# Last layer's second LayerNorm: tokens on the partitions, moments taken with bn_stats during the down stage

### Which function is being tuned?

```python
def layer_norm(x, g, b):
    xf = x.astype(jnp.float32)
    mu = xf.mean(-1, keepdims=True)
    var = jnp.square(xf - mu).mean(-1, keepdims=True)
    return ((xf - mu) * lax.rsqrt(var + LN_EPS) * g + b).astype(x.dtype)

for l in range(DEPTH):                 # DEPTH = 2, ALPHA = (2 * DEPTH) ** 0.25
    ...                                # attention, first norm
    f, cst = conv_ffn(xp, ...)         # gate, up, conv, gelu, then h @ w_down (2816 to 1024)
    xp = layer_norm(ALPHA * xp + f, ln2_g[l], ln2_b[l])
    ...                                # the same for xs
```

### Which lines change?

In the last layer the second norm is done with tokens on the partitions. While the down stage runs, the residual sum of tile o-1 is turned by three transposes (tokens 0 to 127, 128 to 255, and 256 to 319 with 64 unused columns) between the first and second unit of tile o; the turned tiles fill six banks (4, 5, 6 and 7, 1, 2), and the down stage's own tiles alternate between banks 3 and 0. VectorE takes `bn_stats` of each turned block. After the last tile: three `bn_aggr`, a root and a reciprocal of one column per token block, then normalising straight from the banks: VectorE for the prompt tokens (two passes of 128x512 for each of four pieces), ScalarE and GpSimd for the sample tokens. Gain and bias are loaded broadcast to all partitions during the stage. The shift, the squares, the sums and the mean matmuls of this norm are gone. The store order follows the pieces. Semaphore declarations and the six stores are left out below.

```diff
+        r_wide = gates[:].rearrange("p a b -> p (a b)").rearrange("p (k t) -> p k t", k=KC)
+        gamma = nc.alloc_sbuf_tensor_at("gamma", [P, DM], F32, offset=act0)
+        beta = nc.alloc_sbuf_tensor_at("beta", [P, DM], F32, offset=act0 + 4 * KC * TOK)
+        y_stats = sb("y_stats", [P, 3, KC, 6])
+        y_moments = sb("y_moments", [P, 3, 2])
+        y_rstd, y_bias = sb("y_rstd", [P, 3]), sb("y_bias", [P, 1])
...
-        Y_BANKS = bank[4:7] + bank[0:3]
+        Y_BANKS = [[bank[4], bank[5], bank[6]], [bank[7], bank[1], bank[2]]]
+        def y_tile(t, half):
+            return Y_BANKS[half][t][0:P if t < 2 else TS, :]
+        def y_out(t, half):
+            return y_rows[0:P if t < 2 else TS, t, half * DM // 2:(half + 1) * DM // 2]
+        def last_norm(l, norm):
+            return l == DEPTH - 1 and norm == 1
+        def tile_bank(l, tile):
+            if l == DEPTH - 1 and tile[0] == "down":
+                return bank[(3, 0)[tile[1] % 2]]
+            return bank[TILE[tile] % 4]
...
+                    if l == DEPTH - 1 and u == AT[("down", 3, 0)]:
+                        sp.wait_ge(unit_used, SLOTS + unit_n(l, AT[("up", FT - 1)] + 1))
+                        sp.dma_start(gamma[:], A["ln2_g"][l].rearrange("(a d) -> a d", a=1).to_broadcast([P, DM]))\
+                            .then_inc(affine_in, 16)
+                        sp.dma_start(beta[:], A["ln2_b"][l].rearrange("(a d) -> a d", a=1).to_broadcast([P, DM]))\
+                            .then_inc(affine_in, 16)
                     if UNITS[u] is None:
...
+            pool.wait_ge(affine_in, 32)
+            for half in range(2):
+                cols = slice(half * DM // 2, (half + 1) * DM // 2)
+                y = y_out(2, half)
+                pool.wait_ge(y_scaled, half + 1)
+                nc.gpsimd.tensor_tensor(y, y, gamma[0:TS, cols], ALU.mult).then_inc(y_weighed, 1)
+                pool.wait_ge(y_weighed, half + 1)
+                nc.gpsimd.tensor_tensor(y, y, beta[0:TS, cols], ALU.add).then_inc(y_done_pool, 1)
...
+                elif last_norm(l, i) and kind in ("shift", "norm"):
+                    pass
...
+            def turn_y(o):
+                l = DEPTH - 1
+                pe.wait_ge(r_ready, n(l, KC + o + 1, 2 * KC))
+                if o == 0:
+                    pe.wait_ge(tails_turned, n(l, 1, 1))
+                    pe.wait_ge(tail_copied, n(l, 2 * FT, 2 * FT))
+                    pe.wait_ge(h_ready, n(l, FT, FT))
+                elif o % (KC // 2):
+                    pe.wait_ge(y_measured, 3 * o)
+                c = o % (KC // 2) * P
+                for t in range(3):
+                    pe.transpose(Y_BANKS[o // (KC // 2)][t][:, c:c + P], r_wide[:, o, t * P:(t + 1) * P],
+                                 id32).then_inc(y_turned, 1)
...
+                    if l == DEPTH - 1 and UNITS[u] and UNITS[u][0] == "down" and UNITS[u][1] > 0 and UNITS[u][2] == 0:
+                        turn_y(UNITS[u][1] - 1)
+            turn_y(KC - 1)
...
+            def y_part():
+                for t in range(3):
+                    rows = slice(0, P if t < 2 else TS)
+                    act.wait_ge(y_moments_made, t + 1)
+                    sc.activation(y_rstd[rows, t:t + 1], y_moments[rows, t, 1:2], ACT.Sqrt,
+                                  bias=eps_t[rows, :]).then_inc(y_root, 1)
+                act.wait_ge(y_bias_made, 1)
+                for half in range(2):
+                    sc.activation(y_out(2, half), y_tile(2, half), ACT.Identity, bias=y_bias[0:TS, :],
+                                  scale=y_rstd[0:TS, 2:3]).then_inc(y_scaled, 1)
...
+            def y_measure(o):
+                for t in range(3):
+                    rows = slice(0, P if t < 2 else TS)
+                    dve.wait_ge(y_turned, 3 * o + t + 1)
+                    c = o % (KC // 2) * P
+                    ve.bn_stats(y_stats[rows, t, o, :], y_tile(t, o // (KC // 2))[:, c:c + P]).then_inc(y_measured, 1)
+            def y_part():
+                y_measure(KC - 1)
+                for t in range(3):
+                    rows = slice(0, P if t < 2 else TS)
+                    dve.wait_ge(y_measured, 3 * (KC - 1) + t + 1)
+                    ve.bn_aggr(y_moments[rows, t, :],
+                               y_stats[rows, t, :, :].rearrange("p o s -> p (o s)")).then_inc(y_moments_made, 1)
+                for t in (2, 0, 1):
+                    rows = slice(0, P if t < 2 else TS)
+                    dve.wait_ge(y_root, t + 1)
+                    ve.reciprocal(y_rstd[rows, t:t + 1], y_rstd[rows, t:t + 1]).then_inc(y_rstd_made, 1)
+                    if t == 2:
+                        dve.wait_ge(y_rstd_made, 1)
+                        ve.scalar_tensor_tensor(y_bias[rows, :], y_moments[rows, t, 0:1], -1.0, y_rstd[rows, t:t + 1],
+                                                ALU.mult, ALU.mult).then_inc(y_bias_made, 1)
+                dve.wait_ge(affine_in, 32)
+                dve.wait_ge(y_rstd_made, 3)
+                for t in range(2):
+                    for half in range(2):
+                        cols = slice(half * DM // 2, (half + 1) * DM // 2)
+                        ins = ve.scalar_tensor_tensor(y_out(t, half), y_tile(t, half), y_moments[:, t, 0:1],
+                                                      gamma[:, cols], ALU.subtract, ALU.mult)
+                        if half == 1:
+                            link(ins)
+                    for half in range(2):
+                        cols = slice(half * DM // 2, (half + 1) * DM // 2)
+                        ve.scalar_tensor_tensor(y_out(t, half), y_out(t, half), y_rstd[:, t:t + 1], beta[:, cols],
+                                                ALU.mult, ALU.add).then_inc(y_done, 1)
...
+                if last_norm(l, norm):
+                    b = tile_wait(l, (kind, o))
+                    ve.scalar_tensor_tensor(r_wide[:, o, 0:TOK], xT[:, o, :], ALPHA, b[:, 0:TOK], ALU.mult,
+                                            ALU.add).then_inc(r_ready, 1)
+                    return
...
+                    if l == DEPTH - 1 and UNITS[u] and UNITS[u][0] == "down" and UNITS[u][1] > 0 and UNITS[u][2] == 1:
+                        y_measure(UNITS[u][1] - 1)
```

More of the change, by code:

```diff
@@ L257, in build @@
         xT = sb("xT", [P, KC, TOK])
+        act0 = (nc.sbuf_base + 31) // 32 * 32
         act_hi = sb("act_hi", [P, KC, TOK], F32R)
@@ L375, in build @@
         tail_copied, tails_turned = sem("tail_copied"), sem("tails_turned")
-        y_ready, y_turned, y_copied = sem("y_ready"), sem("y_turned"), sem("y_copied")
-        y_copied_act, y_stored = sem("y_copied_act"), sem("y_stored")
+        y_turned, y_measured, y_moments_made = sem("y_turned"), sem("y_measured"), sem("y_moments_made")
+        y_root, y_rstd_made, y_bias_made = sem("y_root"), sem("y_rstd_made"), sem("y_bias_made")
+        y_scaled, y_weighed, affine_in = sem("y_scaled"), sem("y_weighed"), sem("affine_in")
+        y_done, y_done_pool, y_stored = sem("y_done"), sem("y_done_pool"), sem("y_stored")
         rows_free = sem("rows_free")
@@ L518, in _, with y_store @@
                         sp.dma_start(dst, columns(A[w], l, c0 + i * P)).then_inc(landed[slot], 16)
-            for half in range(2):
+            def y_store(t, half):
                 cols = slice(half * DM // 2, (half + 1) * DM // 2)
[L523 to L528, removed]
+                dst = y_prompt[0, t * P:(t + 1) * P, cols] if t < 2 else y_sample[0][:, cols]
+                sp.dma_start(dst, y_out(t, half)).then_inc(y_stored, 16)
+            sp.wait_ge(y_done, 1)
+            y_store(0, 0)
+            sp.wait_ge(y_done, 2)
+            y_store(0, 1)
+            sp.wait_ge(y_done_pool, 1)
+            y_store(2, 0)
+            sp.wait_ge(y_done, 3)
+            y_store(1, 0)
+            sp.wait_ge(y_done_pool, 2)
+            y_store(2, 1)
+            sp.wait_ge(y_done, 4)
+            y_store(1, 1)
             sp.wait_ge(y_stored, 96)
@@ L614, in claim_tile @@
                 at = TILE[tile]
-                if at >= 4:
+                if l == DEPTH - 1 and tile[0] == "down" and tile[1] >= 2:
+                    pe.wait_ge(*tile_released(l, ("down", tile[1] - 2)))
+                elif at >= 4:
                     pe.wait_ge(*tile_released(l, TILES[at - 4]))
-                return bank[at % 4]
+                return tile_bank(l, tile)
             def products(out, slot, n_chunks, hi, lo, k0, begin, end, ready=None, c0=0):
@@ L673, in unit @@
                     k0, k1 = DOWN_CHUNKS[c]
-                    out = claim_tile(l, ("down", i)) if c == 0 else bank[TILE[("down", i)] % 4]
+                    out = claim_tile(l, ("down", i)) if c == 0 else tile_bank(l, ("down", i))
                     mm = products(out[:, 0:TOK], slot, k1 - k0, h_hi, h_lo, k0, c == 0, c == 2, ready)
@@ L967, in after @@
                     h_part(l, FT - 1)
-                elif u in NORM_UNITS:
```

(19 more changed lines are left out.)

### What does the profiler show before the change?

How to read it: one execution, slowest core, us unless ns; L and a number is a source line. 1 busy time by engine, 2 the same in 40 slices (tenths; PEclk the granted TensorE clock), 3 DMA queues, 4 the chain that set the end, 5 groups by cost and what they waited for, 6 DMA issues and landing times.

```text
span 961.7 us, 16399 instructions
## 1 busy us (share of the span) xinstructions
PE 936.3 (97%) x6488; PEld 900.9 (94%) x6488; DVE 603.3 (63%) x1211; ACT 506.5 (53%) x962; POOL 22.0 (2%) x39
## 2 busy tenths in 40 slices
PE   7999999998999999999899999999989999999996
PEld 5989999998999999999898999999989999999993
DVE  4675654678866666545587664548778566664545
ACT  4864454435855565533397544544467555653323
POOL 2000000000000000000000000000000000000000
PEclk9999999999999999999999999999989999999996
DMA  9744434554465554545735444355526555545511
GB/s 271 187 130 134 116 91 126 149 145 122 125 178 146 153 154 136 157 141 157 170 89 137 120 129 120 84 151 151 154 75 177 160 147 152 155 126 159 151 50 55
DMA packets 257765, 132.92 MB, mean 138 GB/s; under 512 B 22454, under 2 KB 254906, under 8 KB 257562
## 3 DMA queue, kind: packets, MB, share of 16 engines
q1 hardware_dynamic: 255930, 126.79, 47.4%
q0 software_dynamic: 1760, 5.09, 1.5%
HBM read 127.42 MB, written 4.57 MB: 137 GB/s over the span
## 4 chain that ended last, share of the span: by engine, by line
PE 97%; DVE 2%; ACT 1%; DMA 0%; issue 0%; SPq 0%; DVEq 0%
PE bank L625 28%; PE bank L626 27%; PE bank L627 27%; PE bank L695 3%; PE bank L840 2%; PE bank L641 1%; PE bank L647 1%; PE bank L644 1%; DVE roped_b L1394 1%; PE bank L799 1%; PE bank L795 1%; PE bank L792 1%; PE bank L814 1%; PE bank L696 1%; DMA gates<-in_x_sample 0%; DVE gates L1387 0%
## 5 line engine op out<-in xcount | busy, mean ns | idle before, releaser
L625 PE MATMUL bank<-act_hi,w_hi 128*128 128x320 f32 x1312 | 411.6, 314 | 0.0
L626 PE MATMUL bank<-act_lo,w_hi 128*128 128x320 f32 x1312 | 405.4, 309 | 0.0
L627 PE MATMUL bank<-act_hi,w_lo 128*128 128x320 f32 x1312 | 405.4, 309 | 0.0
L1161 DVE TENSOR_TENSOR w_lo<-raw,w_hi 128x1024 fp32r<-128x1024 f32 (+1 forms) x236 | 283.8, 1203 | 108.7 <-ACT w_hi L908 108.1
L908 ACT CAST w_hi<-raw 128x1024 fp32r<-128x1024 f32 (+1 forms) x236 | 244.2, 1035 | 154.7 <-PE bank L627 146.9
L625 PEld LDWEIGHTS bank<-act_hi,w_hi 128*128 128x128 f32 x1312 | 246.4, 188 | 2.7 <-DVE w_lo L1161 0.3
L626 PEld LDWEIGHTS bank<-act_lo,w_hi 128*128 128x128 f32 x1312 | 246.4, 188 | 0.2
L627 PEld LDWEIGHTS bank<-act_hi,w_lo 128*128 128x128 f32 x1312 | 246.3, 188 | 0.0
L625 PE MATMUL bank<-h_hi,w_hi 128*128 128x320 f32 x352 | 109.4, 311 | 0.0
L627 PE MATMUL bank<-h_hi,w_lo 128*128 128x320 f32 x352 | 108.8, 309 | 0.0
L626 PE MATMUL bank<-h_lo,w_hi 128*128 128x320 f32 x352 | 108.8, 309 | 0.0
(11 more groups left out here) (197 smaller groups left out, 999.3 us busy)
## 6 DMA issues: line engine op xcount, KB each, us to landing
raw<-in_w_in SPq DMA_DIRECT2D x62, 512.0 KB, 3.9
raw<-in_w_gate SPq DMA_DIRECT2D x44, 512.0 KB, 3.8
raw<-in_w_up SPq DMA_DIRECT2D x44, 512.0 KB, 4.3
raw<-in_w_down SPq DMA_DIRECT2D x32, 448.0 KB, 3.8
raw<-in_w_o SPq DMA_DIRECT2D x16, 512.0 KB, 4.1
raw<-in_w_down SPq DMA_DIRECT2D x16, 512.0 KB, 4.1
raw<-in_w_in SPq DMA_DIRECT2D x16, 256.0 KB, 5.2
raw<-in_w_pa SPq DMA_DIRECT2D x32, 128.0 KB, 2.8
```

The source lines that it names most:

```text
L625: pe.matmul(out, wh, hi[:, k0 + c, :], start=begin and c == 0, stop=False)
L626: pe.matmul(out, wh, lo[:, k0 + c, :], start=False, stop=False)
L627: mm = pe.matmul(out, wl, hi[:, k0 + c, :], start=False, stop=end and c == n_chunks - 1)
L1161: ve.tensor_tensor(w_lo[:, slot, :, :].rearrange("p c e -> p (c e)")[:, 0:w], raw[:, slot, 0:w], hi.bitcast(F32), ALU.subtract).then_inc(l ...
```

### How long did it take before?

| what | value |
|---|---|
| median of 3 runs | 960.76 us |
| the profiled execution | 963.47 us, span 961.7 us |
| TensorE busy | 936.3 us (97%) |
| VectorE busy | 603.3 us (63%) |
| ScalarE busy | 506.5 us (53%) |
| GpSimd busy | 22.0 us (2%) |
| granted TensorE clock, 900 to 940 us | 1.00 |
| granted TensorE clock, 950 to 962 us | 0.50 |

### Did it help?

Change in run time: -0.31%.

The changed kernel takes 959.34 us (median of 19 runs, 956.25 to 961.24). The kernel before, run beside it, takes 963.18 us (19 runs, 959.6 to 965.19). The ratio is 0.9969, 95% interval 0.9957 to 0.998: faster by 0.3%, about 3.0 us (1.9 to 4.1). The two medians lie 3.8 us apart, more than the ratio says, because the runs of the kernel before fall into two groups: nine at 959.6 to 960.8 us and ten at 963.2 to 965.2, with the median in the upper one; the two means, 962.07 and 959.14, lie 2.9 us apart. The traced execution took 958.38 us, its span is 956.6 us; that of before took 963.47 us, with a span of 961.7 us.

What follows compares the result with a forecast made beforehand. TensorE was taken to bound the kernel until the down stage's last matmul, then a chain over all engines. Tail 11.3 us instead of 20.4, stage 2.7 longer: 6.4 gained, 6.0 kept, giving 954.8 us, range 952.8 to 957.2.

Steps and rivals of the forecast that it cites:

- TensorE bounds the stage, and the turns add to it: Down stage: 21 added transposes at 0.155 us, 3.3 us, less the 0.54 us shift matmul; stage ends 2.7 us later.
- The small steps behind the last tile: New tail's start: residual sum 0.5 us, three transposes 0.7, moments, aggregations, square roots and reciprocals 1.9.
- The eight passes of 128x512: New tail: eight VectorE operations of 128x512 at 0.63 us each, 5.1 us, plus 0.2 for links.
- the two links: New tail: 0.2 us added to the 5.1 us of the eight VectorE operations.
- the way to a slower kernel: Tail: GpSimd and VectorE hinder each other, 7 us more; transposes stall TensorE 2 us; about 963 us; slower 0.03.
- the likeliest sum: New tail: 0.5 + 0.7 + 1.9 + 5.3 + 2.9 = 11.3 us instead of 20.4.
- The end of the tail: From the end of the last copy to the end of the span: 2.9 us, which the last store keeps.
- the sum of 6.4: Stage and tail together: tail 11.3 us instead of 20.4, with 2.7 us paid in the stage, gains 6.4 us.
- the forecast 6.0: Whole kernel: of 6.4 us gained, 6.0 kept, to allow for switches between transposes and products.
- The half clock of the removed transposes: Old tail: 24 transposes (32 instructions) run at half clock, 0.62 us a pair, about 10 us in all.
- TensorE has no gap up to the end of the down stage: Ahead of the tail: TensorE bounds the kernel, without a gap, until the last matmul of the down stage.

### Why the prediction failed on the size of the gain

The forecast was 954.8 us, a gain of 6.0. The changed kernel took 959.34 us. By the ratio of 0.9969 (interval 0.9957 to 0.998) the gain is 3.0 us, by the medians 3.8; when both kernels are freed of an unsteady clock in earlier parts it is 3.9 us by the medians (958.81 against 954.88 us) and 4.1 by the means. The direction held, the size did not.

**Main cause of the outcome.** The kernel is faster because the part after its last product shrank from 20.76 to 14.67 us, for 1.73 us more in the down stage: a net of 4.4 us in the traces. It gained less than forecast because VectorE's second normalising pass and GpSimd's work on the sample tokens shut each other out. With GpSimd's four operations left out (the sample rows then lack gain and bias), the eight VectorE passes took 5.62 us instead of 7.86, and the tail 12.37 instead of 14.67 us. With GpSimd at work but the result of the first pass kept in PSUM, the passes again took about 0.75 us each and the kernel 954.67 us. The timed 3.0 us also carries the unsteady clock at earlier norms, told under "The baseline"; how much of the shortfall that is stays open.

**TensorE bounds the stage, and the turns add to it.** The changed kernel turns seven finished tiles by three transposes each inside the down stage, and TensorE was to pay for them. This held: the stage grew. The size was too high: 2.7 us were forecast from 0.155 us per transpose, half of what one had shown at half clock, and 1.73 us were measured. Three transposes between products at full clock delay them by 0.33 us, seven turns by 2.3 us; less the 0.54 us of the dropped shift matmul that is 1.77. With the turns and their statistics moved behind the last tile, the stage was 2.27 us shorter and the tail 7.13 us longer (962.55 us).

**The small steps behind the last tile.** 0.5 us for the residual sum, 0.7 for three transposes and 1.9 for moments, roots and reciprocals were forecast, 3.1 together. They took 3.27 us, from 942.28 to 945.55.

**The eight passes of 128x512.** This is the step that failed: VectorE normalises four pieces in two passes each, and the forecast gave these "at 0.63 us each that is 5.1, with 0.2 for the two links", with no wait for GpSimd. The 0.63 was already low: a copy of this width had been read as 0.69 us, eight times 0.63 is 5.04, and with no GpSimd work the passes and links took 5.62 us instead of 5.3. In the changed kernel they took 7.86 us, because three of the four second passes, which read both the piece and beta from SBUF, ran into a GpSimd operation: 1.08, 1.75 and 1.65 us, against 0.74 for the fourth, which began after GpSimd was done. The rows show waiting, not a slower pace. Three of GpSimd's four operations ended at 947.53, 949.19 and 952.20; the three passes ended at 948.08, 949.75 and 952.75, each 0.55 or 0.56 us later. It went both ways. The two GpSimd operations that began while a pass ran took 1.59 and 1.71 us and ended 1.11 and 1.12 us after that pass; the other two, begun with no such pass under way, took 1.26 and 1.25 us although a pass came while they ran. The first passes read one tensor from PSUM and took 0.74 us each even where GpSimd ran beside them. The Trainium skill, page "SBUF — State Buffer", section "Who interferes with whom", says that a VectorE instruction with two SBUF inputs contends with a GpSimd instruction that reads SBUF, while one with at most one SBUF input does not. The same page of the Trainium skill adds, in the section "SBUF: two separate sides", that whichever starts first keeps the shared ports for its whole instruction and the other fully blocks. This case agrees: up to 1.75 us against 0.74 with both inputs in SBUF, 0.74 us with one in PSUM, the first to come not slowed, and the end of the second tied to the end of the first.

**Contention was named, and given the wrong weight.** The forecast held it as the way to a slower kernel, with 1.5 us for every one of the eight passes, 7 us in all, and left it out of the likeliest sum. It struck three of eight, for 2.24 us in all.

**The end of the tail.** 2.9 us from the last VectorE operation to the end were forecast, 3.2 us (953.41 to 956.6) measured. So 2.6 us for the passes, 0.2 for the small steps and 0.3 for the end were missing from the tail, and 1.0 us too much was charged to the stage: the sum of 6.4 becomes 4.3, which is the 4.4 of the traces but for rounding. With the first pass's result kept in PSUM, stage and tail together took 92.64 us instead of the 98.70 of before, 6.06 less. That this is the forecast 6.0 is partly luck: the stage was charged 1.0 us too much, and that hides most of what the tail still took beyond the forecast.

**The half clock of the removed transposes.** The old kernel ends in 24 transposes, which the change removes from the tail. That they ran at half clock and took 10 us was read rightly. The granted clock was 0.50, the 1.2 GHz level, after TensorE had been idle for 4.7 us. With matmuls whose result nothing reads in that idle time, the kernel before kept the clock at 1.00, 2.4 GHz, and its tail was 18.04 us instead of 20.76. So 2.7 of the 6.1 us that the tail lost could have been had from the clock alone.

**The baseline.** The forecast subtracted from 960.76 us, the median of three runs, and said that TensorE has no gap up to the end of the down stage. Of 19 runs the median was 963.18 us, in two groups, 959.6 to 960.8 and 963.2 to 965.2. And TensorE had gaps: about 3 us of idle time at each of three earlier norms, with a granted clock of 0.94, 0.96 and 0.91 around them in the trace of before. In eight traces the last down stage starts between 857.7 and 863.9 us, and what differs is that clock. With TensorE kept busy there it is 1.00, and the kernel before took 958.22 to 959.61 us, the changed one 953.88 to 955.15. Nine of 19 runs of the kernel before fell in its faster group, but only two of 19 of the changed kernel lay below 957 us; why is not settled. With the idle times filled the means lie 4.1 us apart instead of 2.9, while the medians hardly move (3.9 and 3.8), so how much of the missing gain this explains stays open.

### What carries over to other kernels?

When work is shared out between VectorE and GpSimd, look at where each VectorE operation reads: one of its two tensors in PSUM kept it clear of GpSimd here (0.75 us a pass), both in SBUF made it wait for the end of GpSimd's operation (up to 1.75 us a pass). Work of the tail that needs only finished tiles belongs between the products of the last stage, where three transposes cost 0.33 us and their statistics nothing that the stage shows: seven turns explain its growth. Before two traces are compared, cut them at marks around the change: here 0.74 us of a 5.1 us difference lay in code that was the same.

### What did the hardware show beyond that?

- A gap of TensorE ahead of a stage can cost time beyond its own length. Matmuls in the idle times of three earlier norms, whose results nothing reads, made the kernel before 4 us faster by the ratio 0.996 (963.44 to 958.81 us by the medians), and brought the spread of its runs from 5.9 to 1.4 us. What came back was the clock, from 0.94, 0.96 and 0.91 around these norms to 1.00.
- Transposes of 128x128 f32 between products at the granted clock of 1.00 cost 0.11 us each (three in 0.33 us); a pair at 0.50 had taken 0.62 us, nearly three times as much per instruction. The clock is only part of that: at 1.00, with nothing to wait for, pairs in the tail of the kernel before started every 0.37 us, 0.18 us per instruction. What makes up the rest isn't shown.
- The moments were cheap: three `bn_stats` of 128x128 took 0.69 us and three `bn_aggr` of 128x48 took 0.81 us, where the reciprocal of 128x320 alone had been 2.14 us.
